# Banded attention of a two-block layer stack: where the value products stand among the transposes on TensorE

**Profile.** The page is one execution under the profiler, slowest core; times in us unless marked ns, Lnnn a source line. Parts: engine busy times, 40 slices in busy tenths (PEclk is TensorE's granted clock), DMA queues, the critical chain, the costliest instruction groups (busy, mean ns, idle before and its releaser), DMA issues.

```text
span 3033.5 us, 44898 instructions
## 1 busy us (share of the span) xinstructions
PE 2962.7 (98%) x18007; PEld 2505.7 (83%) x18007; DVE 1558.6 (51%) x2053; ACT 1207.0 (40%) x2033; POOL 1118.1 (37%) x575
## 2 busy tenths in 40 slices
PE   8999999999999999999999999999999999999999
PEld 6877699999998777788888877788878877788887
DVE  4364446563323586622323876477653876454420
ACT  3255431212223455423234546543422446544422
POOL 1302032423344222055456323345554323445543
PEclk9999999999999999999999999999999999999999
DMA  7102024342222233344434212146665312123332
GB/s 231 37 11 43 1 63 143 94 132 70 68 65 63 59 98 90 91 113 109 111 97 119 65 45 63 45 135 183 188 183 163 86 45 63 51 85 96 97 97 91
DMA packets 442378, 279.75 MB, mean 92 GB/s; under 512 B 113610, under 2 KB 419516, under 8 KB 441788
## 3 DMA queue, kind: packets, MB, share of 16 engines
q1 hardware_dynamic: 442172, 276.87, 32.9%
HBM read 274.73 MB, written 2.10 MB: 91 GB/s over the span
## 4 chain that ended last, share of the span: by engine, by line
PE 54%; DVE 4%; POOL 2%; ACT 2%; issue 1%; DMA 1%; DVEq 0%; ACTq 0%; POOLq 0%
PE ps L749 32%; PE ps L1561 4%; PE ps L1069 2%; PE ps L1638 2%; PE ps L1660 1%; POOL WL L2669 1%; PE ps L1008 1%; PE ps L1629 1%; PE ps L1340 1%; PE ps L1701 1%; PE ps L919 1%; PE ps L1370 1%; PE ps L1351 1%; PE ps L1732 1%; PE ps L1596 1%
## 5 line engine op out<-in xcount | busy, mean ns | idle before, releaser
L2669 POOL TENSOR_TENSOR WL<-RAW,WH 128x1024 fp32r<-128x1024 f32 (+2 forms) x335 | 805.5, 2405 | 1506.2 <-ACT WH L1953 1485.1
L749 PE MATMUL ps<-HH,WH 128*128 128x512 f32 (+2 forms) x2080 | 687.6, 368 | 5.2 <-POOL WL L2669 4.2
L749 PE MATMUL ps<-HH,WL 128*128 128x512 f32 (+2 forms) x2080 | 681.5, 365 | 0.0
L749 PE MATMUL ps<-HL,WH 128*128 128x512 f32 (+2 forms) x2080 | 680.8, 364 | 0.0
L1953 ACT ACTIVATE WH<-RAW 128x1024 fp32r<-128x1024 f32 (+2 forms) x335 | 346.4, 1034 | 405.4 <-PE ps L749 247.7
L749 PEld LDWEIGHTS ps<-HH,WH 128*128 128x128 f32 x2080 | 376.4, 188 | 64.3 <-POOL WL L2669 11.5
L749 PEld LDWEIGHTS ps<-HH,WL 128*128 128x128 f32 x2080 | 376.8, 188 | 49.7
L749 PEld LDWEIGHTS ps<-HL,WH 128*128 128x128 f32 x2080 | 376.9, 188 | 48.1
L3019 DVE SCALAR_TENSOR_TENSOR XT<-RAW,CS,XT 128x1024 f32<-128x1024 f32 x77 | 137.2, 1782 | 36.3 <-DMA RAW<-in_w_ada 35.2
L749 PE MATMUL ps<-FH,WH 128*128 128x512 f32 x308 | 120.6, 391 | 2.0 <-POOL WL L2669 2.0
L749 PE MATMUL ps<-FH,WL 128*128 128x512 f32 x308 | 120.0, 390 | 0.0
(11 more groups left out here) (570 smaller groups left out, 5793.4 us busy)
## 6 DMA issues: line engine op xcount, KB each, us to landing
RAW<-in_w_in SPq DMA_DIRECT2D x122, 512.0 KB, 3.9
RAW<-in_w_ada SPq DMA_DIRECT2D x96, 512.0 KB, 3.9
RAW<-in_w_up SPq DMA_DIRECT2D x88, 512.0 KB, 4.3
RAW<-in_w_in SPq DMA_DIRECT2D x72, 256.0 KB, 3.7
RAW<-in_w_mod SPq DMA_DIRECT2D x32, 512.0 KB, 3.6
RAW<-in_w_down SPq DMA_DIRECT2D x32, 512.0 KB, 4.6
WMOD<-in_w_mod SPq DMA_DIRECT2D x8, 1024.0 KB, 14.2
RAW<-in_w_branch SPq DMA_DIRECT2D x16, 512.0 KB, 3.4
```

The source lines that it names most:

```text
L749: ins = nc.tensor.matmul(ps[0:width, c:c + tn], a, b[:, k0 + k, tokens0 + t0:tokens0 + t0 + tn], start=first and k == 0 and i == 0, stop=l ...
L2669: nc.gpsimd.tensor_tensor(wl[:, 0:used], RAW[n % NRAW][:, 0:used], wh[:, 0:used].bitcast(F32), ALU.subtract).then_inc(*up(w_low))
```

**Starting point.**

- median of three runs: 3036.26 us (3035.12 to 3038.42)
- profiled execution: 3035.7 us, its span 3033.5 us
- TensorE (PE) busy: 2962.7 us, 98% of the span
- VectorE (DVE) busy: 1558.6 us, 51%
- ScalarE (ACT) busy: 1207.0 us, 40%
- GpSimd (POOL) busy: 1118.1 us, 37%
- granted TensorE clock: 0.992 of full speed (mean)
- banded attention, layer 0: from the first scores at 161.40 us to the end of the last values at 242.24 us
- banded attention, layer 1: from 1087.75 us to 1156.39 us

**Task.**

```
x   = first_block(x, c, ctx, ...)      # 2 layers: banded attention, latent attention, gated convolution
out = second_block(x, c_2, ...)        # 2 layers: attention, recurrence, dilated attention, feed-forward

def window_attn_latent(q, k, v, k_ctx, v_ctx, sink):      # the branch of the change
    s_loc = q . k over the own block of 128 keys and its two neighbours, |distance| <= 128
    s_ctx = q . k_ctx over all 256 context keys
    p = softmax([s_loc, s_ctx, sink])
    return p_loc @ v + p_ctx @ v_ctx

def ctx_gqa_attn(q, k, v, sink): ...   # layer 0 only: the context's own queries, on the context's keys
```

**Modification.** The two heads' transposes of unit n-1 are brought together, behind the values of unit n-2, which now come directly behind the scores of unit n. Nothing else is changed: no instruction is added or removed, no tile or bank moves, and ScalarE's and VectorE's streams stay as they are.

```
                     if n < N:
                         modulation_units(attention_rows(l, n, True))
-                    if 1 <= n <= N:
-                        transposes(n - 1, 0)
                     if n >= 2:
                         values(n - 2)
                     if 1 <= n <= N:
-                        transposes(n - 1, 1)
+                        for h in range(2):
+                            transposes(n - 1, h)
```

**After the run.** About level: a run takes 0.4% more time than it did.

The changed kernel takes 3047.24 us (median of six runs, 3046.06 to 3051.19), the kernel before 3036.12 (six runs beside them): 11.1 us more, ratio 1.004, 95% interval 1.003 to 1.005. The forecast was 3047.5.

What follows compares the result with a forecast made beforehand. TensorE's own stream was taken as the bound in layer 0, with VectorE close in layer 1. Terms 9.7 + 4.0 - 1.2 - 0.3 - 1.2 + 0.2 gave +11.2 us, forecasting a 3047.5 us median; range 3041 to 3054.

Steps and rivals of the forecast that it cites:

- Head 1 behind head 0, five blocks: In 16 five-block units, head 1's transposes wait for ScalarE's copies out of shared banks: +0.61 us each, +9.7 us.
- Head 1 behind head 0, four and two blocks: With separate banks the heads' transposes run through, saving a passage: -1.2 us in layer 0, -0.3 in layer 1.
- Values behind the scores: In layer 0, values wait for VectorE's copy of head 1, covered only by the next scores: +4.0 us.
- Waits that fade: Where scores already waited for VectorE behind five-block transposes, TensorE's delay fills that wait: -1.2 us.
- The two that I named: Two waits of scores for VectorE behind five-block transposes, expected to shrink by 0.61 of 0.91 and 0.58 of 0.58 us.
- The rest: Scores pass into values at the usual price, probabilities bring no new wait, and the stages' tails add +0.2 us.
- (a) to (d): The four priced terms: five-block heads +9.7, four- and two-block heads -1.2 and -0.3, values behind scores +4.0, fading waits -1.2 us.
- passages decide: Rival: each pass has three passages between kinds of matmul instead of four, 6.1 us less, 3030.2 us; 5%.
- Layer 1 hides its share: Rival: VectorE sets layer 1's pace, so only layer 0's 7.4 us show, 3043.7 us; 17%.
- No wait at the short scores: Rival: values directly behind scores cost nothing, as VectorE's copies begin or finish sooner: +7.2 us, 3043.5 us; 10%.
- a loop through ScalarE: Rival: head 0's later copy delays the exponentials and head 0's transposes wait for them: 11 us more, 3058.9 us; 8%.

Runs made afterwards that it cites:

- five-block half: Against the kernel before, the changed order only in units whose transposes have five blocks, the old order in all others: 3045.2 us.
- experiment with the values last: Against the changed kernel, both heads' transposes stay together but run ahead of the values of unit n-2: 3037.8 us.
- mixed order: Against the changed kernel: five-block units run head 0, values, head 1 as before; all others head 0, head 1, then values: 3031.3 us.
- norm behind the copy: Against the changed kernel, VectorE in passes 5 and 6 copies head 1's transposes ahead of the latent keys' norm product: 3048.9 us.

**Why the prediction was right.**

**Head 1 behind head 0, five blocks: +9.7 forecast, +8.2 measured in the changed kernel's own rows** (16 pairs of 1.89 - 1.38 = 0.51 us). The five-block half's 8.9 us are more, as they hold waits of values too. The mechanism and its place were right, and the first wait to 0.02 us: 1.22 measured, 1.24 taken from the VectorE run at the end of layer 1. The mis-sized part is the fifth block: I had it wait for ScalarE's second copy until 1.73, and end the pair at 1.99. No wait is seen there, since head 1's five run in 0.67 us from 172.70 to 173.37. The pair is 1.89 us where 1.99 was forecast.

**Head 1 behind head 0, four and two blocks: -1.5 forecast, -3.2 measured** before the scores' waits take some back. The single prices came as forecast: eight in 1.02 us, two and two in 0.59. Where the next scores wait for VectorE nothing is gained; in layer 0 those waits rose from 1.1 to 2.1 us in the list of waits.

**Values behind the scores: +4.0 forecast, some +5.7 measured.** With single copies the rows were hit: values 0.94 us behind the scores' start (181.28 to 182.22). With pairs of copies they came 1.25 behind (177.76 to 179.01) against 1.14: TensorE starts 0.25 us behind a pair of VectorE's copies (177.87 + 0.89 to 179.01), and I had used the 0.15 that the earlier trace rows show behind a single one. So the eight short passes cost 4 x 0.62 + 4 x 0.31 = 3.7 against 3.3, and the eleven passes with longer scores 0.19 (173.37 to 174.63 against 1.07) against 0.07: 2.0 against 0.7.

**Waits that fade: -1.2 forecast, -0.9 measured in the list of waits,** -1.4 with the gaps that are too short for the list. Layer 1's listed waits of scores fell from 3.2 to 2.4 us. The two that I named did go, but the passes of the norm's product then made the values wait (0.30 and 0.82 us in layer 1), behind the same VectorE.

**The rest.** Scores pass into values at no extra price: 169.17 to 170.46, 1.29 us for 12, and 1.29 into transposes in the experiment with the values last (188.45 to 189.74). No transposes wait for exponentials. Not in my sum were the passes of the norm's product. In layer 0 the second set of six passes took 21.57 us (183.84 to 205.41) and the third, without it, 20.62 (205.41 to 226.03).

```profile
169.17 1.35 PE L1410 MATMUL ps<-KA,QA 64*128 64x256 f32 x12 [0.29 <-DVE NMAX L3147]
170.46 1.09 PE L1440 MATMUL ps<-PTA,VA 128*64 128x128 f32 x16
```

```profile
188.45 1.36 PE L1410 MATMUL ps<-KA,QA 64*128 64x256 f32 x12 [0.38 <-DVE NMAX L3147]
189.74 0.77 PE L1421 MATMUL ps<-CONST,PA 128*128 128x128 f32 x5
```

The first fence is the changed kernel, the second the one with the values last.

Taken run by run, from start to next start in both traces, the 12.55 us of the two stages come apart like this (rounded, up to 0.1 from the figures above):

| part | forecast, us | measured, us |
|---|---|---|
| heads together, five blocks (all sixteen pairs) | +9.7 | +8.1 |
| passages saved, four and two blocks | -1.5 | -3.2 |
| values behind the scores | +4.0 | +5.8 |
| values behind the norm's product (1.25 in layer 0, 1.06 in layer 1) | none | +2.3 |
| scores' waits (+0.6 in layer 0, -1.4 in layer 1) | -1.2 | -0.8 |
| the stages' ends, and the rest | +0.2 | +0.4 |

The heads and the passages came out 3.3 us below their terms, and the others 4.7 above theirs. That the sum of 11.2 lies so near to 12.55 (and to the 11.1 of the medians) is therefore in good part luck: the mechanisms (a) to (d) are all in the rows, but three sizes are off by 1.6 us or more, and the norm's passes had no term.

Of the rivals, "passages decide" was wrong although the passages' price is real; the mixed order collects 1.4 us of it up to the last scores. "Layer 1 hides its share" fell with 72.87 us, though with the values last layer 1 hid most of it. "No wait at the short scores" fell with the eight waits of 0.55 and 0.24 us in layer 0, and "a loop through ScalarE" because no transposes wait for exponentials.

**What to carry to other kernels.**

Before bringing like work together on an in-order engine, ask what the piece in between was covering: here 1.03 us of values hid a copy out of a shared bank, and the passage saved was worth 0.16. Ask the same of what moves up in its place: here values came directly behind the scores, before VectorE had copied what they read, and moving them last took back 11.8 of 12.5 us. Look for a place in the same trace where the cover is missing already, such as a loop's first or last pass; it gives the price of the wait directly. And regroup only the units that don't share the resource. When a regrouped version turns out faster, look at where in the stage it gains: here over half of the gain lay at the stages' ends and not in the passages.

**What had not been expected of the hardware.**

VectorE's product for the norm reads two tiles from SBUF (`KVRAW` and `RSTDK`). It took 1.01 us alone, 1.22 in the kernel before and 2.16 in the changed one. Beside it GpSimd was subtracting (L2677, L2676 after the change). Before, the changed kernel, and the changed kernel with the norm behind the copy:

```profile
184.01 1.82 POOL L2677 TENSOR_TENSOR KVNL<-GV,KVNH 128x768 fp32r<-128x768 f32 x1 [27.51 <-ACT KVNH L1975]
...
185.42 1.22 DVE L3157 SCALAR_TENSOR_TENSOR GV<-KVRAW,VEC,RSTDK 128x768 f32<-128x768 f32 x1
```

```profile
185.90 1.81 POOL L2676 TENSOR_TENSOR KVNL<-GV,KVNH 128x768 fp32r<-128x768 f32 x1 [30.25 <-ACT KVNH L1974]
...
186.36 2.16 DVE L3156 SCALAR_TENSOR_TENSOR GV<-KVRAW,VEC,RSTDK 128x768 f32<-128x768 f32 x1
```

```profile
185.44 1.82 POOL L2676 TENSOR_TENSOR KVNL<-GV,KVNH 128x768 fp32r<-128x768 f32 x1 [30.58 <-ACT KVNH L1974]
...
186.20 1.87 DVE L3164 SCALAR_TENSOR_TENSOR GV<-KVRAW,VEC,RSTDK 128x768 f32<-128x768 f32 x1
```

Whenever it started, VectorE's second product in layer 0 ended 0.81 us behind GpSimd's end (186.64 - 185.83, 188.52 - 187.71, 188.07 - 187.26), and 0.81 or 0.82 in all nine kernels, as if it stood still until GpSimd had finished. The Trainium skill (SBUF — State Buffer, Who interferes with whom) says that a VectorE instruction with two SBUF inputs contends with a GpSimd instruction that reads SBUF, that the lock on the ports they share is exclusive, and that the order of issue decides who blocks; these rows agree, with VectorE the later one each time.

For the change it means that VectorE's product, which started 0.46 us behind GpSimd's subtraction in place of 1.41, came further under it: the 0.95 us in layer 0 that no step of the prediction had. No experiment took that overlap away alone, but the runs have it in several sizes. In the seven kernels that keep VectorE's order, the product and the pass whose scores start next to it (186.59 to 190.74 in the changed kernel) took 1.22 and 3.20 us, 1.23 and 3.21, 1.37 and 3.35 (twice), 2.16 and 4.15 (twice), 2.17 and 4.16. From 1.22 us on, the pass is longer by just what the product is. In layer 1 the changed kernel's two products took 1.01 us each, and its values waited all the same; there it is VectorE's full stream and not this overlap.
